# Differential attention with its look-ahead raised by one row block, and the norm weight waited for later

## The chip, the cores and the metric

The kernel runs on one core of one Trainium2 chip. The metric is the device time of one execution in microseconds, as the median of several runs.

## What is computed

The program is a chain of two model blocks over 1024 tokens of width 1024, in float32. The change lies in one stage of the second block, the differential attention over 8 heads. Cut to what matters, the reference of that stage is:

```
scale = d ** -0.5                                   # d = 64
def block(args):                                    # 128 rows of queries
    qi, i = args
    qpos = i * Q_BLOCK + jnp.arange(Q_BLOCK)
    rel = qpos[:, None] - kpos[None, :]
    bias = rel_table[t5_bucket(rel)].transpose(2, 0, 1)
    s = jnp.einsum("bqhcd,bkhcd->bhcqk", qi, k) * scale + bias[None, :, None]
    s = jnp.where(rel >= 0, s, -jnp.inf)
    p = jax.nn.softmax(s, axis=-1)
    w = p[:, :, 0] - lam * p[:, :, 1]               # two halves, c = 0 and 1
    return jnp.einsum("bhqk,bkhv->bqhv", w, v)
...
o = rmsnorm(o, subln_w) * (1.0 - lam_init)
y_b = o.reshape(b, L, DA_WIDTH) * jax.nn.silu(g)
```

## The kernel before, in words

`diff_attend` is written engine by engine. Each engine has its own instruction list, runs it strictly in order, and waits on semaphores that the others count up. A head is worked off in eight steps, one for each row block of 128 queries (`TT` = 8); causality makes row block k (128 x (k+1)) columns wide, so the steps grow from 128 to 1024 columns. Both halves (a = 0 and 1) of the differential attention are done in each step. In step k the engines do, in this order:

- TensorE: `logits(k+2)` (past the end: those of the next head), which writes the PSUM region `pS`, one slot for each half, and so waits (`masked`) until `bias` has read the block before; in the steps 4, 5 and 6 a piece of `turn_head` (a transpose of the head before); `values(k-1)`; `turn(k)`, the transposes of the combined weights W.
- VectorE (DVE): `bias(k+1)`, which for each half adds the bias, writes the result to a slot of S and takes the minimum of the row; S has two slots (`qb % 2`), so it waits (`expd`) for the exponentials of two blocks earlier; then `combine(k)`: a reciprocal (which waits for the exponentials of block k), a one-column scalar step and W. Besides it has, once in a head, `squares` (steps 6 and 1), `mean`, `gate` (step 2) and `norm` (step 3).
- ScalarE (ACT): `exps(k+1)`, the two exponentials with their row sums; `move(k)`, which brings the transposed weights from PSUM to ET; `keep(k-1)`, which scales an output block into O; in steps 4, 5 and 6 `move_head`, which brings the transposed head to YT, scaled by the norm weight `sw`; in step 0 `set_bias` of the next head, in step 1 `root`, with table loads around it.
- GpSimd (POOL) has only DMAs: for each head h it waits for all logits of head h, issues the six loads of the parts X of head h+2 (`load_parts`, two buffers), and then stores head h (`store`, after the last `move_head` of that head, which comes in step 6 of head h+1). Before the next load it waits until the store has landed. Together: the parts of head h+2 are loaded behind the store of head h-1.
- SyncE (SP) loads the norm weight, then values and gates of each head, and at the end the first tiles of the stage that follows.

Before the first step, TensorE makes the logits of blocks 0 and 1 and VectorE the minimum of block 0. At the start of the stage VectorE waits for the norm weight and scales it, and ScalarE waits for that before it does anything else.

Of the kernel before, what the change touches and what calls it, by code (L numbers as in the profile page):

```python
# [3927 lines left out]
def diff_attend(nc, tag, start, far, lam, subln, ident, flip, yT, begun, banks):  # L3928


    N = 2 * TT
    with Place(nc, tag) as pl:
        near, X, VG = start.near, start.X, start.VG
        pl.sb("ahead", [P, 2 * len(begun.ahead) * NC])
# [51 lines left out]
        with nc.Block(no_gpsimd_drain=True) as block:  # L3986
# [38 lines left out]
            @block.tensor  # L4025
            def _(pe):
                pe.sem_inc(turned, 2)
                pe.sem_inc(summed, 2)
                pe.sem_inc(h_tr, 2 * PIECES)

                def logits(h, s, qb):
                    if qb == 0:
                        pe.wait_ge(x_ld[s], (h // 2 + 1) * 6 * DMA)
                    for a in range(2):
                        n = h * N + 2 * qb + a
                        pe.wait_ge(masked, n + 1)
                        for c in range(0, (qb + 1) * P, NC):
                            k = min(NC, (qb + 1) * P - c)
                            for part in range(2):
                                mm = pe.matmul(pS[:, a, c // NC, 0:k], X[:, s, a, qb * P:(qb + 1) * P],  # L4040
                                               X[:, s, 2 + 2 * part + a, c:c + k], start=part == 0, stop=part == 1)
                        mm.then_inc(dots, 1)
                    if qb == TT - 1:
                        pe.wait_ge(dots, (h + 1) * N)
                        pe.sem_inc(logits_done, 1)

                def values(h, s, r, qb, first=False):
                    m = h * TT + qb
                    if qb == 0:
                        pe.wait_ge(v_ld[s], (r + 1) * DMA)  # L4050
                    pe.wait_ge(moved, m + 2)
                    if qb - 1 in TURN_STEPS and not first:
                        pe.wait_ge(h_mv, (h - 1) * PIECES + TURN_STEPS.index(qb - 1) + 2)
                    pe.wait_ge(kept, m + 1)
                    for c in range(qb + 1):
                        mm = pe.matmul(pO[:, qb % 2, 0:D_V], ET[:, qb % 2, c, :], VG[s][:, 0, c, :],
                                       start=c == 0, stop=c == qb)
                    mm.then_inc(summed, 1)

                def turn(h, qb):  # L4060
                    m = h * TT + qb
                    pe.wait_ge(comb, m + 3)
                    pe.wait_ge(moved, m + 1)
                    for c in range(qb + 1):
                        mm = pe.transpose(pE[:, c, :], W[:, qb % 2, c * P:(c + 1) * P], ident[:, :])
                    mm.then_inc(turned, 1)

                def turn_head(h, s, i, b):

                    pe.wait_ge(hn, h + 1)  # L4070
                    if i >= 2:
                        pe.wait_ge(h_mv, h * PIECES + i)
                    at, end = TURN_TILES[i]
                    for c in range(at, end):
                        mm = pe.transpose(pH[:, b, c - at, :], O[:, s, c, :], ident[:, :])
                    mm.then_inc(h_tr, 1)

                def body(h, s, r, first, last):
                    if first:
                        logits(h, s, 0)  # L4080
                        logits(h, s, 1)
                    for k in range(TT):
                        if k + 2 < TT:
                            logits(h, s, k + 2)
                        elif not last:
                            logits(h + 1, 1 - s, k + 2 - TT)
                        if k in TURN_STEPS and not first:
                            pe.wait_ge(kept, h * TT + k)
                            turn_head(h - 1, 1 - s, TURN_STEPS.index(k), (k - 1) % 2)
                        if k > 0:  # L4090
                            values(h, s, r, k - 1, first)
                        elif not first:
                            values(h - 1, 1 - s, r if s else r - 1, TT - 1, h == 1)
                        turn(h, k)
                        if last and k == TT - 2:
                            pe.wait_ge(masked, 2 + D_H * N)
                            begun.multiply(pe, banks, 0, range(0, 2))
                        if last and k == TT - 1:
                            begun.multiply(pe, banks, 0, range(2, HT))
                heads(pe, body)  # L4100
                values(D_H - 1, 1, (D_H - 1) // 2, TT - 1)
                begun.multiply(pe, banks, 1, range(HT))
                pe.wait_ge(kept, D_H * TT + 2)
                for i in range(PIECES):
                    turn_head(D_H - 1, 1, i, i % 2)

            @block.vector
            def _(dve):
                dve.sem_inc(masked, 2)
                dve.sem_inc(comb, 2)  # L4110
                dve.sem_inc(gat, 2)
                dve.wait_ge(w_ld, DMA)
                dve.tensor_scalar(sw[:, :], sw[:, :], 1.0 - LAM_INIT, None, ALU.mult).then_inc(sw_in, 1)

                def gate(h, s):
                    dve.wait_ge(g_ld[s], (h // 2 + 1) * DMA)
                    dve.tensor_tensor(O[:, s, :, :], O[:, s, :, :], VG[s][:, 1, :, :], ALU.mult).then_inc(gat, 1)
# [1 line left out]
                def bias(h, s, qb):  # L4119
                    w, m = (qb + 1) * P, h * TT + qb  # L4120
                    v = mx[:, qb % 4, :, :]
                    if qb == 0:
                        dve.wait_ge(b_in, 2 * (h + 1))
                    for a in range(2):
                        dve.wait_ge(dots, 2 * m + a + 1)
                        dve.wait_ge(expd, 2 * m + a + 1)
                        dve.sem_inc(passed, 1)
                        dve.tensor_tensor_reduce(S[:, qb % 2, a, 0:w], pS[:, a, :, :].rearrange("p a b -> p (a b)")[:, 0:w],  # L4128
                                                 B[:, s, L - w:L], -D_QK ** -0.5, -GONE, ALU.add, ALU.min,
                                                 v[:, a, 0:1]).then_inc(masked, 1)  # L4130

                def combine(h, qb):
                    m, w = h * TT + qb, (qb + 1) * P
                    v = mx[:, qb % 4, :, :]
                    dve.wait_ge(expd, 2 * m + 6)
                    dve.reciprocal(v[:, :, 3:4], v[:, :, 2:3]).then_inc(inv, 1)
                    dve.wait_ge(inv, 2 * m + 1)
                    dve.tensor_scalar(v[:, 1, 3:4], v[:, 1, 3:4], lam[:, :], v[:, 0, 2:3], ALU.mult, ALU.mult).then_inc(inv, 1)
                    dve.wait_ge(inv, 2 * m + 2)
                    dve.wait_ge(turned, m + 1)  # L4140
                    dve.scalar_tensor_tensor(W[:, qb % 2, 0:w], E[:, qb % 2, 1, 0:w], v[:, 1, 3:4], E[:, qb % 2, 0, 0:w],
                                             ALU.mult, ALU.add).then_inc(comb, 1)
# [20 lines left out]

                def body(h, s, r, first, last):
                    if first:
                        bias(h, s, 0)
                    for k in range(TT):
                        if k + 1 < TT:
                            bias(h, s, k + 1)
                        elif not last:  # L4170
                            bias(h + 1, 1 - s, 0)
                        combine(h, k)
                        if k == 5 and last:
                            begun.subtract(dve)
                        if k == SQUARE_STEPS[0]:
                            squares(h, s, 0)
                        if k == SQUARE_STEPS[1] and not first:
                            squares(h - 1, 1 - s, 1)
                            mean(h - 1, 1 - s)
                        if k == GATE_STEP and not first:  # L4180
                            gate(h - 1, 1 - s)
                        if k == NORM_STEP and not first:
                            norm(h - 1, 1 - s)
# [7 lines left out]
            def _(act):  # L4191
# [1 line left out]
                act.sem_inc(moved, 1)  # L4193
                act.sem_inc(kept, 2)
                act.sem_inc(h_mv, 1)
                act.wait_ge(sw_in, 1)

                def keep(h, s, qb):
                    act.wait_ge(summed, h * TT + qb + 3)
# [29 lines left out]

                def move_head(h, i, b):  # L4230
                    act.wait_ge(h_tr, (h + 2) * PIECES + i + 1)
                    if i == 0:
                        act.wait_ge(yt_free, h + 1)
                    at, end = TURN_TILES[i]
                    act.activation(YT[:, at:end, :], pH[:, b, 0:end - at, :], ACT.Copy, scale=sw[:, :]).then_inc(h_mv, 1)
# [717 lines left out]
```

## Time and profile before

| what | us |
|---|---|
| median of 3 runs | 3968.61 (3966.84 to 3976.55) |
| the profiled execution's own time | 3959.81 |
| its span, first to last instruction | 3958.1 |
| busy in the span: TensorE | 3673.8 |
| busy in the span: VectorE | 2569.7 |
| busy in the span: ScalarE | 1838.0 |

The profile is of one execution. Busy times are over the whole span, of which the attention is one stage among many; times in the rows count from the start of the span. L4040 is line 4040 of the kernel: `logits` is L4040, `bias` L4128, `combine` L4136 to L4141, `exps` L4217, `turn` L4065, `move` L4224, `values` L4056, `turn_head` L4075, `keep` L4203, `move_head` L4235, `set_bias` L4208 and L4210, the store L4009, the loads of the parts L3566 and L3569.

### The profile page before, as it was taken

The page shows a single profiled execution, that of the slowest core. Times are in us where ns is not written, and L with a number is a line of the kernel's source. Part 1 is how long each engine was busy: PE and PEld are TensorE (multiplying, and loading weights), DVE is VectorE, ACT ScalarE, POOL GpSimd, SP SyncE. Part 2 cuts the span into 40 slices and gives each one's busy share as a digit, 9 for nine tenths or more (in the row PEclk, how much of TensorE's full clock was granted, in tenths as well). Part 3 has the DMA queues.
Part 4 walks back from the last instruction along what each step waited for, and adds up shares of the span by engine and source line. Part 5 has one row for each costly group of instructions (what it writes and reads, how often), then busy time and mean ns, then how long its engine had stood idle before and what let it go on. Part 6 is the DMA issues. An engine that isn't in the chain of part 4 may idle for free. (4 is left out here: it accounts for less than half of the span.)

```text
span 3958.1 us, 53254 instructions
## 1 busy us (share of the span) xinstructions
PE 3673.8 (93%) x19688; PEld 3118.6 (79%) x19688; DVE 2569.7 (65%) x4349; ACT 1838.0 (46%) x3397; POOL 1180.2 (30%) x1132
## 2 busy tenths in 40 slices
PE   7999778888999999999999878889999999999898
PEld 6868566677888778788887767778899999999876
DVE  6679683427677666322676568877566776776666
ACT  3255555325333334421444457754546555555544
POOL 1423100132111100211245451100565665665500
PEclk9989899999999999999999999999999999999999
DMA  4322310553567575421245586865211111111064
GB/s 154 111 77 86 99 36 32 179 199 122 171 238 256 208 253 181 144 92 68 67 130 168 173 184 118 158 205 159 78 44 43 44 49 44 44 49 43 22 236 141
DMA packets 348749, 485.36 MB, mean 123 GB/s; under 512 B 45435, under 2 KB 219036, under 8 KB 344636
## 3 DMA queue, kind: packets, MB, share of 16 engines
q1 hardware_dynamic: 311580, 371.33, 29.8%
q0 software_dynamic: 34608, 106.45, 9.2%
q10 hardware_dynamic: 2304, 4.20, 0.3%
q8 instruction: 157, 2.57, 0.3%
q14 instruction: 100, 0.82, 0.1%
HBM read 337.43 MB, written 144.47 MB: 122 GB/s over the span
## 5 line engine op out<-in xcount | busy, mean ns | idle before, releaser
L119 PE MATMUL banks<-l_first_ws,l_XT 128*128 128x256 f32 x2880 | 359.6, 284 | 0.0
L119 PEld LDWEIGHTS banks<-l_first_ws,l_XT 128*128 128x128 f32 x2880 | 348.8, 192 | 0.0
L119 PE MATMUL banks<-l_XT,hg_ws 128*128 128x512 f32 x1440 | 344.3, 395 | 0.0
L119 PEld LDWEIGHTS banks<-l_XT,hg_ws 128*128 128x128 f32 x1440 | 267.5, 189 | 52.8
L4608 DVE TENSOR_TENSOR hg_DD<-hg_Q,hg_DD 128x256 f32<-128x256 f32 x224 | 204.5, 913 | 73.4 <-ACT hg_DD L4681 73.3
L4755 POOL TENSOR_TENSOR hg_DD<-hg_BB 128x256 f32<-128x256 f32 x224 | 174.2, 778 | 259.2 <-PE banks L4508 133.5
L119 PE MATMUL even_bank<-l_first_ws,l_XT 128*128 128x512 f32 x888 | 206.2, 390 | 3.2 <-PEq L909 1.9
L119 PE MATMUL even_bank<-even_ws,l_XT 128*128 128x512 f32 x876 | 204.4, 390 | 0.0
L119 PEld LDWEIGHTS even_bank<-l_first_ws,l_XT 128*128 128x128 f32 x888 | 166.2, 188 | 40.8 <-issue 6.0
L119 PEld LDWEIGHTS even_bank<-even_ws,l_XT 128*128 128x128 f32 x876 | 163.9, 188 | 34.0
L119 PE MATMUL am_g_acc<-l_XT,am_ws 128*128 128x512 f32 x768 | 176.1, 392 | 0.0
L4756 POOL TENSOR_TENSOR hg_DD<-hg_BB 128x256 f32<-128x256 f32 x224 | 170.6, 762 | 0.0
L119 PEld LDWEIGHTS am_g_acc<-l_XT,am_ws 128*128 128x128 f32 x768 | 144.2, 188 | 32.3 <-issue 0.8
L119 PE MATMUL down_acc<-down_first_split 128*128 128x512 f32 x696 | 162.7, 392 | 3.3 <-PEq L1494 3.3
L4608 DVE TENSOR_TENSOR hg_DD<-hg_KK,hg_DD 128x256 f32<-128x256 f32 x224 | 165.5, 739 | 0.0
L119 PEld LDWEIGHTS down_acc<-down_first_split 128*128 128x128 f32 x696 | 131.7, 189 | 31.3 <-issue 3.7
L4723 ACT ACTIVATE hg_junk<-banks 128x128 f32<-128x128 f32 x128 | 35.5, 277 | 226.8 <-DVE hg_O L4625 226.8
L4508 PE MATMUL banks<-hg_DD 128*128 128x128 f32 x896 | 120.1, 277 | 13.6 <-DVE hg_AT L4562 10.3
L3146 ACT ACTIVATE even_stage<-even_bank 128x512 f32<-128x512 f32 x48 | 28.7, 598 | 218.6 <-PE even_bank L119 218.6
L4508 PEld LDWEIGHTS banks<-hg_DD 128*128 128x128 f32 x896 | 114.4, 194 | 17.9 <-DVE hg_DD L4608 7.4
L4040 PE MATMUL banks<-da_first_X 128*128 128x512 f32 (+3 forms) x384 | 96.2, 390 | 32.7 <-DVE da_mx L4128 27.4
L4681 ACT ACTIVATE hg_DD<-hg_DD 128x1024 f32<-128x1024 f32 x112 | 118.4, 1057 | 12.2 <-POOL hg_DD L4756 11.7
(741 smaller groups left out, 9261.2 us busy)
## 6 DMA issues: line engine op xcount, KB each, us to landing
l_first_raw<-in_odd_w_in SPq DMA_DIRECT2D x64, 512.0 KB, 5.5
l_first_raw<-in_even_w_in SPq DMA_DIRECT2D x16, 1024.0 KB, 5.4
l_room_tiles<-hidden SPq DMA_DIRECT2D x63, 256.0 KB, 6.7
da_first_X<-q_k_hi POOLq DMA_DIRECT2D x24, 512.0 KB, 7.7
da_first_X<-q_k_lo POOLq DMA_DIRECT2D x24, 512.0 KB, 13.4
l_room_tiles<-y_even SPq DMA_DIRECT2D x45, 256.0 KB, 6.2
ffn_y<-in_w_ffn_down SPq DMA_DIRECT2D x22, 512.0 KB, 4.6
weight_sums_w_ffn_down<-ffn_y SPq DMA_DIRECT2D x11, 1024.0 KB, 4.2
```

What stands on the lines that cost most here:

```text
L119: mm = pe.matmul(out, lhs(p, k), rhs(q, k), start=start and i == 0, stop=stop and i == n - 1, skip_group_check=skip)
L3146: act.activation(stage[:, i % B, :], bank[:, i % B, :], chunks[i // G][2]).then_inc(moved, 1)
L4040: mm = pe.matmul(pS[:, a, c // NC, 0:k], X[:, s, a, qb * P:(qb + 1) * P], X[:, s, 2 + 2 * part + a, c:c + k], start=part == 0, stop=part == 1)
L4508: mm = pe.matmul(pA[:, u % 2, i * P:(i + 1) * P], DD[:, buf(n, l), 0, i, :], DD[:, buf(n, l), 1, i, :], start=True, stop=True, skip_group_ ...
L4608: last = dve.tensor_tensor(d, sides(x[:, s, :], h)[:, :, e, :, u, :], d, ALU.mult)
L4681: act.activation(d, d, ACT.Exp).then_inc(es, 1)
L4723: act.activation(junk[:, j % 2, :], pO[:, j % 2, 0:R_D], ACT.Square, accum_out=hs[:, sb, 0, j:j + 1]).then_inc(sqd, 1)
L4755: pool.tensor_tensor(factors(n, j, 1)[:, :, :, 1 - e, :], b[:, :, :, 1 - e, :], mid, ALU.subtract)
L4756: last = pool.tensor_tensor(factors(n, j, 0)[:, :, :, e, :], mid, b[:, :, :, e, :], ALU.subtract)
```

## The change

The look-ahead becomes a number, `AHEAD` = 2. VectorE makes `bias(k+2)` in step k in place of `bias(k+1)`, and TensorE `logits(k+3)` in place of `logits(k+2)`; ahead of the first step there are two minima and three blocks of logits. Where this passes the end of a head, it goes on with the first blocks of the next. The number of slots of S and of `pS` is as before. VectorE's wait for the norm weight and the step that scales it move from the start of the stage into step 3 of the first head, behind `combine`; ScalarE's wait for it moves to the first `move_head`.

```diff
     N = 2 * TT
+    AHEAD = 2
+    WEIGHT_STEP = 3
...
                 def body(h, s, r, first, last):
                     if first:
-                        logits(h, s, 0)
-                        logits(h, s, 1)
+                        for k in range(AHEAD + 1):
+                            logits(h, s, k)
                     for k in range(TT):
-                        if k + 2 < TT:
-                            logits(h, s, k + 2)
+                        if k + AHEAD + 1 < TT:
+                            logits(h, s, k + AHEAD + 1)
                         elif not last:
-                            logits(h + 1, 1 - s, k + 2 - TT)
+                            logits(h + 1, 1 - s, k + AHEAD + 1 - TT)
...
                 dve.sem_inc(gat, 2)
-                dve.wait_ge(w_ld, DMA)
-                dve.tensor_scalar(sw[:, :], sw[:, :], 1.0 - LAM_INIT, None, ALU.mult).then_inc(sw_in, 1)
-
...
                 def body(h, s, r, first, last):
                     if first:
-                        bias(h, s, 0)
+                        for k in range(AHEAD):
+                            bias(h, s, k)
                     for k in range(TT):
-                        if k + 1 < TT:
-                            bias(h, s, k + 1)
+                        if k + AHEAD < TT:
+                            bias(h, s, k + AHEAD)
                         elif not last:
-                            bias(h + 1, 1 - s, 0)
+                            bias(h + 1, 1 - s, k + AHEAD - TT)
                         combine(h, k)
+                        if k == WEIGHT_STEP and first:
+                            dve.wait_ge(w_ld, DMA)
+                            dve.tensor_scalar(sw[:, :], sw[:, :], 1.0 - LAM_INIT, None, ALU.mult).then_inc(sw_in, 1)
...
                 act.sem_inc(h_mv, 1)
-                act.wait_ge(sw_in, 1)
...
                 def move_head(h, i, b):
                     act.wait_ge(h_tr, (h + 2) * PIECES + i + 1)
+                    if (h, i) == (0, 0):
+                        act.wait_ge(sw_in, 1)
```

## Rows read from the trace of the kernel before

**Rows 1.** Busy time by windows, one for each head: columns as its second line says.

```profile
core 0: us, PE busy (x) PEld busy (x) DVE busy (x) ACT busy (x) POOL busy (x), PEclk, DMA share, GB/s
...
2460.40:2491.50 31.10, 24.93 (x161) 21.47 (x160) 26.28 (x64) 23.69 (x55) 4.15 (x7) 0.95 0.82 153
...
2522.20:2552.30 30.10, 26.12 (x165) 22.95 (x164) 26.10 (x64) 24.12 (x57) 4.14 (x7) 0.89 0.87 158
...
sum 184.30, PE 151.86 PEld 131.84 DVE 157.07 ACT 143.99 POOL 20.73; mean PE 25.31 PEld 21.97 DVE 26.18 ACT 24.00 POOL 3.46
```

**Rows 2.** Waits in 2374 to 2636: us in total, times, longest.

```profile
ACT da_ET L4224 <- PE banks L4065: 50.5, 37, 3.4
...
DVE da_mx L4136 <- ACT da_E L4217: 11.8, 19, 1.0
DVE da_junk L4147 <- ACT da_O L4203: 10.8, 8, 6.9
...
DVE da_S L4128 <- PE banks L4040: 9.0, 12, 0.9
...
DVE da_S L4128 <- ACT da_E L4217: 0.9, 4, 0.3
```

**Rows 3.** Time line of POOL and PEld, and issue-to-landing times of the parts' last piece.

```profile
2433.06 0.58 POOL L4009 DMA_DIRECT2D y_even<-da_YT  x1 [34.92 <-ACT da_YT L4235]
...
L3569 POOL DMA_DIRECT2D da_first_X<-q_k_lo x1: 642/642/642, 2439.5 to 2439.5; - x1
DMA to landing us min/median/max: 14.6/15.6/16.7
...
2555.21 0.58 POOL L4009 DMA_DIRECT2D y_even<-da_YT  x1 [22.93 <-ACT da_YT L4235]
...
2562.83 0.62 POOL L3569 DMA_DIRECT2D da_first_X<-q_k_lo  x1
...
DMA to landing us min/median/max: 16.3/17.5/18.6
...
2581.51 0.52 PEld L4040 LDWEIGHTS banks<-da_first_X 128*128 128x128 f32 x4 [0.34 <-DMA da_first_X<-q_k_lo]
```

**Rows 4.** Time line, steps 5 and 6 of head 2: start, us, instruction, idle before.

```profile
2454.03 1.02 DVE L4141 SCALAR_TENSOR_TENSOR da_W<-da_E,da_mx 128x768 f32<-128x768 f32 x1
...
2455.34 0.52 PE L4075 MATMUL banks<-ident,da_O 128*128 128x128 f32 x3 [0.30 <-PE banks L4040]
2455.56 1.04 ACT L4217 ACTIVATE da_E<-da_S,da_mx 128x896 f32<-128x896 f32 x1
...
2457.39 0.64 PE L4040 MATMUL banks<-da_first_X 128*128 128x128 f32 x4
...
2457.67 0.81 ACT L4224 ACTIVATE da_ET<-banks 128x768 f32<-128x768 f32 x1 [0.98 <-PE banks L4065]
...
2463.19 0.58 POOL L4009 DMA_DIRECT2D y_even<-da_YT  x1 [23.07 <-ACT da_YT L4235]
```

**Rows 5.** Time line, start of the stage.

```profile
2373.46 1.09 PE L4040 MATMUL banks<-da_first_X 128*128 128x128 f32 x4 [5.07 <-DVEq L4109]
...
2375.03 0.84 ACT L4208 ACTIVATE da_B<-dif_far 128x768 f32<-128x768 f32 x1 [6.00 <-DVE da_sw L4113]
```

**Rows 6.** Instructions of three VectorE lines: duration ns min/median/max, first and last start, forms.

```profile
L4128 DVE CUSTOM_DVE_ANT_0 da_S<-banks,da_B x128: 291/754/1225, 2376.4 to 2613.9; 128x128 f32<-128x128 f32 x16, 128x256 f32<-128x256 f32 x16, 128x384 f32<-128x384 f32 x16, 128x512 f32<-128x512 f32 x16
...
L4138 DVE TENSOR_SCALAR da_mx<-da_mx,dif_lam x64: 272/273/275, 2379.2 to 2618.3; 128x1 f32<-128x1 f32 x64
...
L4141 DVE SCALAR_TENSOR_TENSOR da_W<-da_E,da_mx x64: 350/818/1286, 2379.5 to 2618.6; 128x128 f32<-128x128 f32 x8, 128x256 f32<-128x256 f32 x8, 128x384 f32<-128x384 f32 x8, 128x512 f32<-128x512 f32 x8
```

**Rows 7.** Time line, from step 7 of head 2 to step 1 of head 3.

```profile
2462.01 1.28 DVE L4141 SCALAR_TENSOR_TENSOR da_W<-da_E,da_mx 128x1024 f32<-128x1024 f32 x1
...
2467.35 0.17 DVE L4136 RECIPROCAL da_mx<-da_mx 128x2 f32<-128x2 f32 x1 [0.71 <-ACT da_E L4217]
```

**Rows 8.** Windows of 2 us inside head 2: columns as in rows 1.

```profile
2440.00:2442.00 2.00, 0.38 (x2) 0.34 (x3) 1.49 (x5) 1.98 (x7) 0.12 (x1) 1.00 1.31 203
...
2444.00:2446.00 2.00, 1.98 (x8) 1.48 (x7) 1.96 (x6) 1.99 (x6) 0.00 (x0) 0.50 1.32 204
```

## The prediction

> **What bounds the kernel now.** I read the split of the span by windows first, then the waits, then the time line of one head. Only one stage is touched, the differential attention, eight heads from 2373 to 2633 us. In six heads of it [rows 1] VectorE is busy 26.2 of 30.7 us on average, TensorE 25.3, ScalarE 24.0. So no engine is full, VectorE is nearest to it, and all the change could win in a head is VectorE's 4.5 idle us. The waits name what that idle time is [rows 2]: the reciprocal that opens `combine` waits for the exponentials (11.8 us in 19 places), `bias` waits for logits (9.0 us in 12), the squares wait for `keep` (10.8, of which 6.9 once, in the tail).
>
> A fourth resource shows only in the DMA rows. The parts of head h+2 are issued by POOL behind the store of head h-1, so a store starts a chain. After the first such store at 2433.06 the last of six pieces was issued at 2439.5 and landed 16.7 us later, at 2456.2: 23.1 us after the store [rows 3]. The logits of head 3 that need it began at 2457.39 [rows 4], 1.2 us later. For head 7 the store was at 2555.21, the landing at 2562.83 + 18.6 = 2581.4 (26.2 us), and the weight load for the logits waited 0.34 us for it [rows 3]. Five heads (3 to 7) are loaded this way; the three between lie between these two. So the parts arrive just in time.
>
> **The change part by part.**
>
> *The start.* DVE and ACT no longer wait for the norm weight. TensorE's first logits start at 2373.46, just released by DVE's opening increment, so the engines enter the stage at about 2373.4; `set_bias` starts at 2375.03, released by the scaled weight [rows 5]. It can start at 2373.4: **-1.6 us**. The long wait in the table is mostly the end of the stage before. The weight's tensor_scalar moves into step 3 of head 0; like the other one-column one it takes at most 0.27 us [rows 6]: +0.2. ScalarE's wait for it stands before the first `move_head`, in head 1, over 20 us later: nothing. It could cost something only if the load came later than that. The load's place in SP's queue is unchanged.
>
> *Logits one block earlier.* `pS` still has one slot for each half, so `logits(k+3)` waits for `bias(k+2)` as `logits(k+2)` waited for `bias(k+1)`. The count of instructions is the same. What moves is the work around it on TensorE's in-order queue: `logits(h+1, 0)`, with its wait for the parts of head h+1, now stands in step 5, ahead of `turn_head`, `values(4)` and `turn(5)`, instead of in step 6. The transfer does not move, since its store comes in step 6 of the head before, behind `move_head`. So what is late next is the landing. From the landing the new chain to the next store is: the logits 0.64 by their row; then, as in step 5 now, from `turn_head` at 2455.34 to the `move` at 2457.67, 2.33; then `move`, exponentials and `move_head`, to the store issue at 2463.19, 5.52 [rows 4]. Sum 8.5. The period of this loop is 8.5 plus 23.1 for the first and 26.2 for the last head, 24.2 in the mean of the five: 31.6 to 34.7, mean 32.7. Now a head takes 30.7 [rows 1]: +2.0 each. Matmuls overlap the start of the next ones, so the chain is a little long; I take 1.8 each, **9.0 for five heads**. From below, this is nothing, if TensorE reaches that place later than the data anyway (see the rivals); from above it is 14, if all five meet the last one's 26.2 less 1.2 (32.7 + 0.8 against 30.7).
>
> *Minima one block earlier.* S has two slots and keeps them. `bias(k+2)` writes the slot that `exps(k)` reads, so it waits for `exps(k)`. Now `bias(k+1)` stands between `combine(k-1)` and the wait of `combine(k)`; it covers up to two reductions of 1.2 us [rows 6]. The change takes this cover away: the wait for `exps(k)` comes first. Queued behind it on VectorE is `combine(k)`, and for that TensorE's turn and ScalarE's move wait. Step 6: after W of block 5 (2454.03 + 1.02 = 2455.05) VectorE would go straight to `bias(h+1, 0)`, which needs the exponentials of block 6. The second of the two, from 2455.56, ends at 2456.60, and the read of its accumulator comes behind it: 1.6 to 1.7 after W [rows 4]. Against that only the first, narrow reduction (0.29 at 128 columns [rows 6]) is left to do, so it idles about 1.6 in all. Step 1: W of block 7 ends at 2463.29, the exponentials of block 1 are done at 2467.35 [rows 7], 4.1 later, the first half some 0.5 before (an estimate by width from the 1.04 of 896 columns in [rows 4]). In between VectorE has `bias(2)` (twice 0.56, by width between the ends in [rows 6]) and `combine(0)` (0.17 + 0.27 + 0.35 and gaps): 1.8. It idles 1.7. Step 3: the exponentials stand behind `root` and its two table loads; I put what is left of the wait at 0.7, as the reciprocal's in [rows 7]. Together 4.0, where the named waits now come to 3.2 a head ((11.8 + 9.0 + 0.9 + 10.8 - 6.9) / 8, [rows 2]). **+0.85 a head** where the transfer does not set the pace; where it does, this lies within its wait. From both sides: -3.2 if every wait goes, +2 if none of the old ones goes. I take the middle because [rows 4] and [rows 7] put both arrival times where I need them. The Trainium skill ("Perfetto Trace Analysis", section "Optimization Strategy") says that the same gap repeating on the engine that should be saturated can mean too few buffers for the next tile. By that rule, looking ahead without a third S makes the gap rather than closing it; by it alone the sum would be seven times 0.85 less the start, +4.5; by the rows of the loads it is more. The trace of before cannot show it, since its VectorE hardly waits for S.
>
> *Sum.* -1.6 + 0.2, head 0 nothing (it has no arrival and no square, gate or norm work; 1 either way), +0.85 for head 1, +9.0 for the five loaded heads; the last head nothing, since it has no next head to start and its tail stays: **+8.5 us**, 0.2%. The profiled execution took 3959.8 (span 3958.1 and 1.7 around it): 3968.3. The median of the three runs is 8.8 above that execution, so for a median I say 3968.6 + 8.5 = **3977**. The likeliest case's own range is +4 to +14: 3973 to 3983.
>
> **The rivals.**
>
> *The transfer stays hidden* (0.25). If TensorE arrives at step 5 only when the parts are there, because VectorE's new waits delay it or because the transfer is quicker, only the S waits and the start remain: -1.4 + 7 x (0 to 0.85), so -1 to +5, say 3970. For it: TensorE's logits wait for `bias`, so VectorE's new waits of 4.0 a head delay TensorE too, and 2 of them ahead of step 5 would cover the parts. Against it: the period would have to exceed the loop's 31.6 to 34.7. The Trainium skill ("DMA: Bandwidth & Descriptors", section "Measured" under Bandwidth) gives 341 GB/s for transfers of 1 MB; by an estimate from that figure the six half-megabyte pieces take 9 us, and this rival would hold. The rows have 16.7 to 18.6 for the last piece alone [rows 3], and they decide.
>
> *TensorE's clock falls on the chain* (0.20; this one is slower). In 2440 to 2442 TensorE was busy 0.38 of 2 us, and in 2444 to 2446 the granted clock was 0.50, the 1.2 GHz level [rows 8]. Once in each head it does this. Where it lands in step 2 or 3 the head takes 30.1, where it lands in step 4 31.1 [rows 1]: a price of 1.0. The new wait for the parts adds idle time of 1 to 2 us in step 5, straight ahead of the chain to the store, some 3 us of which are matmuls (0.64 and 2.33 above); at half the clock up to 3 more. If it falls there in every head from 3 on, five times 1.5 to 2 come on top, between the two prices: +16 to +19, 3986; at the whole price +24. It decides from the point where the wait in step 5 is as long as that pause, 1.6 us.
>
> *The waits go* (0.07; faster). If the earlier minima let ScalarE run ahead so that `exps(k)` is done before `bias(k+2)` comes, the 11.8 and 9.0 us vanish with the start's 1.4: -22, 3946. Against it: `exps(k)` starts behind `move(k-2)`, which waits for TensorE's turn, not for the minimum (50.5 us of ScalarE's waits in the stage are for turns [rows 2]).
>
> *The rest* (0.48) is the forecast, about a quarter of it beyond the bound for slower.
>
> **How the numbers follow.** A measurement of this kernel tells about 0.3% (12 us) from no change. Faster: 0.07. Slower: the clock case 0.20 and 0.12 of the forecast, 0.32. Same: 0.36 + 0.25 = 0.61. The range takes in the hidden transfer with a few us for the unknown head 0 (-6) and the clock case nearly whole (+24): 3962 to 3993. Outside stay the faster case and the far tail of the clock case.
>
> **What would show it.** In the profile after: weight loads or matmuls of L4040's logits waiting for the DMA of the parts 1 to 3 us in each of heads 3 to 7 (now 0.3 in all); `bias` waiting for `exps` some 3 us a head (now 0.9 in the stage [rows 2]), the reciprocal and the wait for logits near nothing; store to store 31.5 to 33; the stage's start 1.6 earlier. Wrong, if the parts' wait is absent, if VectorE's idle time in a head falls below 4 us, or if the time moves outside this stage.

## The result and the profile after

The changed kernel takes 3981.51 us (median of 12 runs) where the kernel before takes 3968.08 beside it: a ratio of 1.0035, 95% interval 1.0027 to 1.0043. It is slower by 13.4 us, where 8.5 were forecast. That is a little more than the 12 that I took for the bound between no change (chance 0.61) and slower (0.32).

The two profiled executions stand further apart than the medians (3989.3 and 3959.8). Of these 29.5 us, 12.7 arise ahead of the stage, in code that the change doesn't touch: the first logits come at 2386.14, against 2373.46 [rows 5], and in the profiles of the experiments they come anywhere from 2376.9 to 2389.7. So what follows is measured inside the stage, from its first logits to the first product of the stage behind it that follows the last transposes: 260.5 us before, 274.8 after. It falls into three parts: up to the first store of a head 59.6 and 59.8, from there to the sixth store (the five loaded heads) 153.9 and 167.3, and the rest 47.0 and 47.7. The loss lies in the five loaded heads.

The busy times of the page, after:

```profile
PE 3696.4 (93%) x19688; PEld 3135.5 (79%) x19688; DVE 2572.2 (65%) x4349; ACT 1838.0 (46%) x3397; POOL 1177.8 (30%) x1132
```

VectorE and ScalarE do what they did; nothing was added to their work. The windows after, for heads 1, 3 and 4, each from the minimum of its first block to that of the next head (columns as in [rows 1]):

```profile
core 0: us, PE busy (x) PEld busy (x) DVE busy (x) ACT busy (x) POOL busy (x), PEclk, DMA share, GB/s
2408.40:2439.70 31.30, 25.78 (x167) 21.96 (x165) 25.96 (x64) 23.33 (x55) 0.00 (x0) 0.95 0.71 121
2471.07:2502.68 31.61, 24.62 (x156) 21.00 (x156) 26.09 (x64) 24.24 (x57) 4.15 (x7) 0.94 0.81 150
2502.68:2537.09 34.41, 26.92 (x163) 23.21 (x161) 26.08 (x64) 24.62 (x57) 4.14 (x7) 0.90 0.76 139
```

VectorE is still busy for 26 us, but the head has grown from 30.1 to 31.1 [rows 1] to between 31.3 and 34.4; its idle time went from 4.5 to as much as 8.3. Where it went, the waits of the stage after say (us in total, times, longest):

```profile
ACT da_ET L4226 <- PE banks L4067: 70.1, 39, 3.9
...
DVE da_S L4127 <- ACT da_E L4219: 26.7, 18, 3.1
...
PEld banks L4042 <- DMA da_first_X<-q_k_lo: 10.3, 5, 3.4
...
DVE da_junk L4146 <- ACT da_O L4205: 6.6, 1, 6.6
...
DVE da_S L4127 <- PE banks L4042: 5.3, 5, 2.2
```

Against [rows 2], the reciprocal's wait for exponentials fell from 11.8 to 1.2, and the wait for logits from 9.0 to 5.3. In their place the minimum waits for the exponentials that free its slot of S (0.9 before), and the logits wait for the DMA of the parts, five times. The turns come later too: ScalarE's wait for them rose from 50.5 to 70.1.

### The profile page after: what moved, and what is told of

It reads as the page before. It is cut to its first block and busy times, and to the rows that moved or that the text cites. A ratio compares the mean times of both kernels' runs of the same rounds, so it can differ in the third digit from the quotient of the medians.

```text
span 3987.5 us, 53260 instructions
## 1 busy us (share of the span) xinstructions
PE 3696.4 (93%) x19688; PEld 3135.5 (79%) x19688; DVE 2572.2 (65%) x4349; ACT 1838.0 (46%) x3397; POOL 1177.8 (30%) x1132
## 3 DMA queue, kind: packets, MB, share of 16 engines
q1 hardware_dynamic: 311580, 371.33, 29.5%
## 5 line engine op out<-in xcount | busy, mean ns | idle before, releaser
L119 PEld LDWEIGHTS down_acc<-down_first_split 128*128 128x128 f32 x696 | 131.7, 189 | 31.3 <-issue 3.7
L4512 PE MATMUL banks<-hg_DD 128*128 128x128 f32 x896 | 121.8, 280 | 13.0 <-DVE hg_AT L4566 10.3
L4127 DVE CUSTOM_DVE_ANT_0 da_S<-banks,da_B 128x256 f32<-128x256 f32 (+7 forms) x128 | 93.0, 755 | 52.0 <-ACT da_E L4219 26.7
```

Of the source, the lines that this page charges most:

```text
L119: mm = pe.matmul(out, lhs(p, k), rhs(q, k), start=start and i == 0, stop=stop and i == n - 1, skip_group_check=skip)
L4512: mm = pe.matmul(pA[:, u % 2, i * P:(i + 1) * P], DD[:, buf(n, l), 0, i, :], DD[:, buf(n, l), 1, i, :], start=True, stop=True, skip_group_ ...
```

## The experiments

My theory: the logits of the next head now stand on TensorE's queue at a place that comes before the parts land, all that stands behind them waits with them, and so a head lasts as long as the loop store, load, landing, store. Rivals: the wait for S alone makes the loss; or the wait for the parts does so only through TensorE's clock, which falls in it. All runs in one table; heads are the five intervals from store to store:

| run | heads, us | their sum | stage | ratio to before |
|---|---|---|---|---|
| before | 30.1 31.7 30.2 30.2 31.8 | 153.9 | 260.5 | 1 |
| after | 31.6 34.1 34.6 31.7 35.2 | 167.3 | 274.8 | 1.0035 [1.0027, 1.0043] |
| e1 | 31.3 31.5 31.4 31.2 31.4 | 156.7 | 265.1 | 1.0023 [1.0013, 1.0034] |
| e2 | 33.7 32.9 32.5 33.5 35.0 | 167.4 | 273.3 | 1.0042 [1.0030, 1.0055] |
| e3 | 30.0 30.1 30.0 29.8 30.0 | 149.8 | 254.6 | 0.9988 [0.9980, 0.9997] |
| e4 | 30.1 30.2 30.2 29.9 31.8 | 152.2 | 257.4 | 0.9999 [0.9990, 1.0008] |
| e5 | 32.1 31.6 37.2 31.7 37.2 | 169.7 | 278.0 | 1.0047 [1.0035, 1.0059] |
| e6 | 31.3 31.5 31.4 31.1 31.3 | 156.7 | 264.0 | 1.0015 [1.0006, 1.0023] |
| e7 | 31.4 31.3 31.3 31.3 31.6 | 157.0 | 266.4 | 1.0028 [1.0016, 1.0040] |
| e8 | 30.1 30.2 31.7 30.1 31.8 | 153.9 | 255.2 | 0.9992 [0.9983, 1.0001] |
| e9 | 34.1 34.3 34.1 34.0 34.0 | 170.5 | 277.8 | 1.0058 [1.0045, 1.0071] |
| e10 | 30.0 30.1 30.0 29.8 29.9 | 149.7 | 255.3 | 1.0007 [0.9996, 1.0018] |
| e11 | 31.9 32.0 31.8 31.8 35.6 | 163.1 | 271.7 | 1.0032 [1.0021, 1.0042] |

**e1 and e6: parts loaded ahead of the store.** POOL issues the loads of head h+3 before it waits for the store of head h, so a load no longer hangs on a store.

```diff
-                for h in range(D_H):
+                def load(h):
                     if h + 2 < D_H:
                         pool.wait_ge(logits_done, h + 1)
                         start.load_parts(pool, h + 2)
+                load(0)
+                for h in range(D_H):
+                    load(h + 1)
                     store(h)
```

> The changed kernel, with one difference: POOL issues the loads of the parts of head h+2 as soon as the logits of head h are done, ahead of the store of head h-1 instead of behind it. Stage time is from the first logits to the first product of the next stage: 260.5 us before, 274.8 after the change. Theory (arrival of the parts, in step 5, sets the pace of heads 3 to 7; the wait for S costs 0.85 a head besides): no wait of logits for the parts, all heads near the 31.3 us of heads 1 and 2, stage 264, time 0.1% over the kernel before. Rival 1 (the wait for S alone): the stage stays near 274, time 0.35% over. Rival 2 (TensorE's clock falls on the chain to the store, whatever the parts do): some heads stay at 34, stage 269 or more.

> The changed kernel with early loads of the parts, once more (its stage was 265.1 us, yet its median 0.23% over the kernel before, more than the 0.1% expected). Theory: stage 263 to 267 again, heads near 31.3, time 0.1 to 0.2% over. If the stage comes out near 270, the early loads give less than the first profile showed.

The long heads are gone in both, and all five last 31.1 to 31.5. No wait of logits for the parts is left in the list; the wait for S is, in the waits of e6:

```profile
DVE da_S L4131 <- ACT da_E L4223: 20.9, 16, 1.6
```

So the loop through the store makes 10.6 of the 13.4 us (167.3 - 156.7). The other 2.8, or 0.6 a head, are what the wait for S costs, net of the waits that the change took away. TensorE's clock is not what is left: in both runs some of these heads have a mean granted clock of 1.00 and some of 0.95, and both kinds last 31.1 to 31.5. By the ratios the two leave +9 and +6 us against before, which their stages (+4.6, +3.5) explain only in part; the intervals of these ratios reach some 4 us to either side.

**e2: a third slot for S.** Block m writes slot m % 3; the third slot lies in a tensor that the next stage's loads fill, whose last two wait for the exponentials.

```diff
...
-                        dve.wait_ge(expd, 2 * m + a + 1)
+                        dve.wait_ge(expd, max(1, 2 * m + a - 1))
...
-                        dve.tensor_tensor_reduce(S[:, qb % 2, a, 0:w], pS[:, a, :, :].rearrange("p a b -> p (a b)")[:, 0:w],
+                        dve.tensor_tensor_reduce(slot(m, a, w), pS[:, a, :, :].rearrange("p a b -> p (a b)")[:, 0:w],
...
```

> The changed kernel with a third slot of S, so that the minimum of block k+2 waits for the exponentials of block k-1 and not of block k (the slot lies where tiles of the next stage are loaded, and the last two of those five pairs of loads wait for the last exponentials). Theory: VectorE's waits for S (26.7 us in the stage) go, but heads 3 to 7 still wait for the parts in step 5, so only heads 1 and 2 get shorter (31.3 to about 29.5), stage 270, time 0.25% over the kernel before. Rival 1 (S alone): all heads near 29, stage under 258, faster than before.

The wait for S falls from 26.7 us to 1.1, and nothing is won: the heads last 32.5 to 35.0. The waits of e2:

```profile
DVE da_mx L4141 <- ACT da_E L4225: 17.9, 16, 2.7
...
PEld banks L4048 <- DMA da_first_X<-q_k_lo: 15.7, 5, 4.3
```

TensorE comes to its logits earlier and waits longer for the parts, 15.7 us in place of 10.3. Its stage took 273.3 us, some more than the 270 that I had put down. This falsifies the rival that the wait for S alone makes the loss, and it bears on the rule of the Trainium skill that the prediction weighed ("Perfetto Trace Analysis", "Optimization Strategy": the same gap repeating can mean too few buffers). The gap did repeat and more slots did remove it, but 1.0042 shows no gain as long as the transfer sets the pace.

**e3: the third slot and the early parts together.** The edits of e1 and e2.

> Both at once: third slot of S and early loads of the parts, the rest as in the changed kernel. Theory: neither wait is left; VectorE's 27.4 us of work in a head and short gaps remain, heads of 28.5 to 29.5 us, stage 248 to 252, time 0.2 to 0.3% under the kernel before. If either of the two were no cause, this would come out as the one of the two runs that removes the true cause does. If TensorE or ScalarE takes over as the bound, heads stay over 30.

The heads fall to 30.0 and the stage to 254.6, short of what I expected. Its ratio is the lowest here: 3963.0 us, 0.12% faster than before, though the interval of e8's 0.9992 overlaps its own. A head is only 0.8 shorter than before on average. The reciprocal's wait for the exponentials, 11.8 before and 1.2 in the changed kernel, is back, in the waits of e3:

```profile
DVE da_mx L4145 <- ACT da_E L4229: 13.7, 16, 1.6
```

The clock differs as well: over the five heads its mean is 1.00 in e3 and 0.93 before. Two heads of e4 (the next run) also ran at 1.00 and lasted 30.1 and 30.2, against 30.0 here. So most of the 0.8 is that the two long heads of before are absent; what the look-ahead itself wins at a full clock is 0.1 to 0.3 a head.

**e4: the early parts on the kernel before.** The edit of e1 on the other kernel.

> The kernel before with early loads of the parts alone. Theory: there the parts land 0.2 to 2.2 us ahead of their use (one wait of 0.34), so moving them earlier gives nothing: stage 260 to 261, same time. Rival: if the arrival already held the kernel before, the stage gets shorter by 2 us or more.

No difference (0.9999). So the arrival of the parts did not hold the kernel before; its place in step 6 left it just enough room. The stage's 257.4 is under the 260 to 261 that I had put. Of the 3.2 us against before, 1.5 lie ahead of the first store and 1.7 in the five heads, above all in the second, which takes 30.2 in place of 31.7 and has a mean granted clock of 1.00 in place of 0.95. Such heads move: in e8, which has the queues of before, the third is the long one instead of the second.

**e5: the changed kernel again.** No edit.

> The changed kernel itself once more, for what differs from one execution to the next: the stage, 274.8 us in its first profile, by the theory 270 to 277 (five heads of 31.6 to 35 us by the arrivals, two of 31.3), with waits of the logits for the parts in all five; time 0.3 to 0.4% over the kernel before. If TensorE's clock made the long heads (34 us) of the first profile, they may stand at other heads now.

The ratio repeats (1.0047). The five waits for the parts are 1.58, 0.94, 4.57, 1.25 and 5.18 here, and the heads with the longest two last 37.2, over the 35 that I had put, as the stage's 278.0 is over the 277. The parts came 26.7 and 27.3 us after the store there. In the first of the two the store landed 4.0 us after its issue in place of 2.9, and the last load took 19.1 us from issue to landing; in the second the store took 2.9, GpSimd paused 1.2 us between two of the loads, and the last load took 19.6. In the other three heads it took 16.8 to 17.3. Why the loads took longer was not settled.

**e7: the logits behind the turn.** In step 5 alone, `logits(h+1, 0)` moves behind `turn_head`, `values` and `turn`; the loads stay behind the store.

```diff
-                        elif not last:
+                        elif not last and k > TT - AHEAD - 1:
                             logits(h + 1, 1 - s, k + AHEAD + 1 - TT)
...
                         turn(h, k)
+                        if not last and k == TT - AHEAD - 1:
+                            logits(h + 1, 1 - s, 0)
```

> The changed kernel with one difference on TensorE: in step 5 the first logits of the next head stand behind the turn of block 5 and not ahead of it; loads, S and the other steps as changed. Theory (not the arrival as such, but what is queued behind the waiting logits on TensorE, makes the loss): the parts still land at the same distance from the store, TensorE may still wait for them, but values and turn of step 5 go first, so the heads fall to 31 to 31.6 us, stage 264 to 267, time 0.1 to 0.2% over the kernel before. Rival (the landing itself is the bound wherever the logits stand): no change against the changed kernel, stage 272 to 276.

The parts are loaded as late as in the changed kernel, yet the long heads are gone and 0.7 us of waiting for the parts is left. It is not the landing as such that costs, but what is queued behind the instruction that waits for it. The heads and the stage show this; the ratio, 1.0028, does not, since its interval overlaps that of the changed kernel.

**e8: the norm weight alone.** `AHEAD = 1`, the rest of the change kept.

> The kernel before with the later wait for the norm weight alone (look-ahead of one as before). Theory: the start is 1.6 to 1.9 us shorter and nothing else moves: first minimum 1.05 us behind the first logits (2.9 before), stage 258 to 259.5, same time. Rival: the wait was hidden by something else, the stage stays at 260.5.

The first minimum comes 0.98 us after the first logits. The stage, 255.2 us, is shorter than expected by more than the weight can give: 4.0 of the 5.3 us against before lie ahead of the first store, 1.3 behind the sixth, and the five heads together are as before. The interval of the ratio includes 1.

**e9 and e11: TensorE kept busy in the wait.** Ahead of the wait for the parts, 16 (e9) or 6 (e11) products of the identity are written to a region of `pS` that the logits then overwrite. The edit of e9:

```diff
                     if qb == 0:
+                        if h >= 3:
+                            pe.wait_ge(masked, h * N + 1)
+                            for _ in range(16):
+                                pe.matmul(pS[:, 0, 0, 0:P], ident[:, :], ident[:, :], start=True, stop=True)
                         pe.wait_ge(x_ld[s], (h // 2 + 1) * 6 * DMA)
```

> The changed kernel with added work: ahead of the wait for the parts of heads 3 to 7, TensorE does 16 products of the identity with itself, 128 columns wide, into the slot of pS that the logits then overwrite (their result is not used). They take about 2.2 us and fill most of the wait of 1 to 5 us; everything else is as changed. Theory with the clock (the long heads of 34 to 37 us come from TensorE's clock falling in or after the wait for the parts, on the chain from the landing to the next store): the clock stays at full there, heads of 31.6 to 33 us, stage 267 to 272. Theory of the arrival alone (the long heads come from the landing by itself): no better than the changed kernel's 275 to 278, or longer by what the added products cost where the wait is short.

> As the run with 16 added products in the wait, with 6. The 16 took 3.7 us instead of the 2.2 expected, longer than the wait, and made every head 34.0 to 34.3; the clock was full after them. 6 take about 1.4 us, less than or about the wait. Theory with the clock: full clock on the chain behind the wait, a short wait for the parts left, heads of 31.6 to 32.7 us (landing at 23 to 24 us behind the store plus the chain of 8.5), none over 33.5, stage 266 to 271. Theory of the arrival alone: long heads of 34 to 37 as in both executions of the changed kernel, stage 273 to 278.

In e9 the products took 3.74 us and outlasted the wait (0.3 us of it is left in all), so they cost more than the clock can give back: all heads 34.0 to 34.3, the chains behind them at a granted clock of 1.00. In e11 they took 1.50; each shows as two matmuls in the rows. Time line of TensorE in e11, first head 3, then head 7:

```profile
2463.32 1.50 PE L4038 MATMUL banks<-ident 128*128 128x128 f32 x12
2464.68 0.66 PE L4046 MATMUL banks<-da_first_X 128*128 128x128 f32 x4
2465.18 0.51 PE L4081 MATMUL banks<-ident,da_O 128*128 128x128 f32 x3
2465.53 1.28 PE L4062 MATMUL banks<-da_first_VG,da_ET 128*128 128x128 f32 x10
...
2594.24 0.67 PE L4046 MATMUL banks<-da_first_X 128*128 128x128 f32 x4 [1.98 <-DMA da_first_X<-q_k_lo]
2594.73 0.85 PE L4081 MATMUL banks<-ident,da_O 128*128 128x128 f32 x3
2595.38 2.34 PE L4062 MATMUL banks<-da_first_VG,da_ET 128*128 128x128 f32 x10
```

And windows of e11 over the `values` of both (columns as above):

```profile
2466.00:2468.00 2.00, 2.00 (x20) 1.98 (x18) 1.07 (x7) 1.49 (x3) 0.00 (x0) 1.00 0.02 5
2596.00:2598.00 2.00, 2.00 (x12) 2.00 (x11) 1.97 (x3) 0.00 (x0) 0.00 (x0) 0.50 0.98 361
```

In head 3 the logits follow the products without idle time, the clock stays at 1.00 (2.4 GHz) and ten matmuls of `values` take 1.28 us. In head 7 the parts came 1.98 us after the products ended; behind that idle time the clock is 0.50 (1.2 GHz), and the same ten take 2.34. Four heads last 31.8 to 32.0 with work added, and only the one with idle time left lasts 35.6, over the 33.5 that I had put as the most. Of these 3.7 us more, 1.6 lie in the chain from the logits to the next store (9.97 against 8.33 in head 3), the other 2 ahead of it, where the parts came later. e2 shows the same without added work: behind waits of 2.82 and 2.72 us two of its chains took 9.98 and 10.01 at a mean clock of 0.83, and behind one of 3.31, where the clock stayed at 1.00, 8.35. So the fall of the clock is part of the long heads, the later landing the other part, and the length of the wait alone does not tell whether the clock falls. The medians (1.0032, and 1.0035 and 1.0047 for the changed kernel) are too close to show it by themselves.

**e10: e3 with the turn ahead of the values.** On TensorE, `turn(k)` moves ahead of `values(k-1)`, so that ScalarE gets its turns earlier.

```diff
+                        turn(h, k)
                         if k > 0:
                             values(h, s, r, k - 1, first)
                         elif not first:
                             values(h - 1, 1 - s, r if s else r - 1, TT - 1, h == 1)
-                        turn(h, k)
```

> Third slot of S and early loads as in the run that had both (heads of 30.0 us, where the reciprocal still waits for the exponentials, 13.7 us in all), and on TensorE the turn of block k ahead of the values of block k-1. If what is left is the chain combine, turn, move, exponentials, with the values queued ahead of the turn, ScalarE's waits for the turn (50.5 us) and the reciprocal's fall, heads of 29 us, stage 246 to 249, time 0.3% under the kernel before. If the turn now waits for W while the values could have run, heads stay at 30 or more.

The waits of e10 (in e3 the second and third were 50.5 and 13.7, and the first is not in its list):

```profile
PEld banks L4077 <- DVE da_W L4150: 31.8, 39, 4.2
ACT da_ET L4236 <- PE banks L4077: 30.6, 21, 2.5
...
DVE da_mx L4145 <- ACT da_E L4229: 7.5, 10, 1.0
```

Those two waits fall by more than a third, and the heads stay at 30.0. As in the second case of the expectation, the turn now waits for W, 31.8 us in 39 places: the edit put one wait in the place of another. So the run doesn't tell whether the chain from `combine` to the exponentials holds the head. What does was not found.

## Why the prediction was right, and where its size was off

**The start: right.** After, set_bias, logits and the first minimum:

```profile
2385.78 0.84 ACT L4210 ACTIVATE da_B<-dif_far 128x768 f32<-128x768 f32 x1 [4.04 <-PEq L3639]
...
2386.14 1.09 PE L4042 MATMUL banks<-da_first_X 128*128 128x128 f32 x4 [5.03 <-DVEq L4111]
...
2387.15 0.29 DVE L4127 CUSTOM_DVE_ANT_0 da_S<-banks,da_B 128x128 f32<-128x128 f32 x1 [9.13 <-ACT da_B L4212]
```

`set_bias` starts before the logits, where it started 1.57 after them [rows 5], and the first minimum follows the logits by 1.0 in place of 2.9 (2376.4 [rows 6] less 2373.46): -1.9, against -1.6 forecast.

**Minima: right in place and size.** After, VectorE's minima of blocks 3 and 5 of head 2 and the two of the next head's first block:

```profile
2449.93 0.69 DVE L4127 CUSTOM_DVE_ANT_0 da_S<-banks,da_B 128x512 f32<-128x512 f32 x1 [1.65 <-ACT da_E L4219]
...
2458.37 0.96 DVE L4127 CUSTOM_DVE_ANT_0 da_S<-banks,da_B 128x768 f32<-128x768 f32 x1 [0.82 <-issue]
...
2471.07 0.29 DVE L4127 CUSTOM_DVE_ANT_0 da_S<-banks,da_B 128x128 f32<-128x128 f32 x1 [1.25 <-ACT da_E L4219]
...
2471.97 0.29 DVE L4127 CUSTOM_DVE_ANT_0 da_S<-banks,da_B 128x128 f32<-128x128 f32 x1 [0.60 <-issue]
```

Step 1 waits 1.65 (forecast 1.7), step 3 0.82 (0.7), step 6 1.25 and 0.60 (1.6). For 0.82 and 0.60 the rows name no releaser; I put them down to the exponentials too, since ScalarE's read of their sum ended 0.17 us ahead of the minimum both times (at 2458.20 and 2471.80), as it did for the 1.65 (2449.76). Alone, as in e1, e6 and e7, the change in the minima makes a head some 0.6 longer; I said 0.85, and that it would lie within the wait for the parts where that sets the pace.

**The arrival of the parts: right in place, in mechanism and in the landing.** Time lines after: the stores, and the weight loads of the logits in step 5 with their wait:

```profile
2445.89 0.58 POOL L4011 DMA_DIRECT2D y_even<-da_YT  x1 [37.51 <-ACT da_YT L4239]
...
2469.14 0.52 PEld L4042 LDWEIGHTS banks<-da_first_X 128*128 128x128 f32 x4 [1.09 <-DMA da_first_X<-q_k_lo]
...
2477.48 0.58 POOL L4011 DMA_DIRECT2D y_even<-da_YT  x1 [24.55 <-ACT da_YT L4239]
...
2501.62 0.52 PEld L4042 LDWEIGHTS banks<-da_first_X 128*128 128x128 f32 x4 [1.95 <-DMA da_first_X<-q_k_lo]
...
2511.61 0.58 POOL L4011 DMA_DIRECT2D y_even<-da_YT  x1 [27.09 <-ACT da_YT L4239]
...
2536.27 0.46 PEld L4042 LDWEIGHTS banks<-da_first_X 128*128 128x128 f32 x2 [2.58 <-DMA da_first_X<-q_k_lo]
...
2546.24 0.58 POOL L4011 DMA_DIRECT2D y_even<-da_YT  x1 [26.51 <-ACT da_YT L4239]
...
2569.62 0.52 PEld L4042 LDWEIGHTS banks<-da_first_X 128*128 128x128 f32 x4 [1.31 <-DMA da_first_X<-q_k_lo]
...
2577.98 0.58 POOL L4011 DMA_DIRECT2D y_even<-da_YT  x1 [24.69 <-ACT da_YT L4239]
...
2603.45 0.52 PEld L4042 LDWEIGHTS banks<-da_first_X 128*128 128x128 f32 x4 [3.40 <-DMA da_first_X<-q_k_lo]
...
2613.19 0.58 POOL L4011 DMA_DIRECT2D y_even<-da_YT  x1 [26.96 <-ACT da_YT L4239]
```

Read it as a loop. From a store to the landing pass 23.3, 24.1, 24.7, 23.4 and 25.5 us, in the mean 24.2, as forecast. That the mean is met this closely is in part luck: in e5 it is 24.9, in e2 23.9. From the landing to the next store pass 8.3, 10.0, 10.0, 8.4 and 9.7. The two sum to the interval of the stores, and e1 and e7, which open the loop at either end, show that it sets it.

**The term that was mis-sized: the chain from landing to store, 8.5 less 0.2, with the clock left out of it.** Windows after, over the five chains (columns as above):

```profile
2469.14:2477.48 8.34, 7.51 (x58) 6.80 (x59) 5.99 (x17) 8.18 (x19) 0.00 (x0) 1.00 0.12 28
2501.62:2511.61 9.99, 9.19 (x58) 8.39 (x59) 5.31 (x16) 7.32 (x17) 0.00 (x1) 0.83 0.06 14
2536.27:2546.24 9.97, 9.16 (x58) 8.38 (x59) 5.29 (x16) 6.70 (x17) 0.00 (x0) 0.83 0.04 10
2569.62:2577.98 8.36, 7.76 (x58) 6.82 (x59) 5.80 (x17) 7.98 (x18) 0.00 (x1) 1.00 0.11 27
2603.45:2613.19 9.74, 9.14 (x58) 8.37 (x59) 5.28 (x16) 5.87 (x15) 0.00 (x1) 0.82 0.42 152
```

Each has the same 58 matmuls. Two take 8.34 and 8.36 at a full clock: there the forecast's 8.3 is right. The three behind the waits of 1.95, 2.58 and 3.40 have a mean granted clock of 0.82 or 0.83, TensorE is busy some 1.5 us longer with the same work, and they take 1.4 to 1.6 us more than the other two, 4.6 together. So the clock makes nearly the whole error: 9.0 + 4.6, and 0.2 because even the full-clock chains are a little over 8.3, less 0.4 because the five heads of before took 30.8 and not 30.7, come to the 13.4 measured. I had the clock as a rival that excludes the forecast; it joined it, in three heads of five, at the low end of its price of 1.5 to 2. The condition that I gave it, a wait as long as 1.6 us, fits the five waits here but not the one of 3.31 in e2. Of the signs, store to store came out at the 31.5 to 33 that I gave in two heads and above it in three, and the wait for logits is 5.3 and not near nothing. Around the five heads the first two came out at +0.2 (forecast -0.6) and the rest at +0.7 (forecast 0).

**The rivals.** The hidden transfer: absent, with five waits of 1.1 to 3.4; e1 and e6 show its heads once the transfer is made early. The clock: true in part, as told. The waits go: no, since ScalarE's wait for turns rose. Time outside the stage: the medians differ by 13.4, the stages by 14.3, so the change shows no loss there. In each of the eleven experiments, though, the ratio stands 1 to 8 us above what the difference of the stages gives (in e10 the stage is 5.2 shorter and the ratio makes +2.8). Every stage here comes from one execution, that of before too, and whether its 260.5 is on the long side or something outside the stage differs was not settled.

## What to carry to other kernels

On an engine that runs its list in order, work ahead by one step moves a wait as well as the work: ask which instructions now stand behind it, and whether what they release (here a store) starts the very transfer that is waited for. A buffer and a transfer that are both just in time have to be relieved together; a third slot alone gave 1.0042 and early loads alone 1.0015 to 1.0023, both together 0.9988. Even so the gain on the kernel before is 0.12%: work ahead by one step is worth little where the waits that it takes away come back at another place. When a wait is added ahead of a chain of matmuls, cost the chain at the half clock also, as a term of the forecast and not as a rival to it.

## What the runs showed of the hardware that was not expected

With 1.5 us of useless products added to TensorE heads were shorter (31.8 to 32.0 in e11, against 34.1, 34.6 and 35.2 in three of the changed kernel). Some 1.6 us of that is the chain, which ran at 2.4 GHz (8.3 us) where idle time of 2 to 3.4 us had been followed by the 1.2 GHz level (9.7 to 10.0); the rest is parts that landed sooner, which the products need not have caused. The six loads of the parts, 3.1 MB, took 19.8 us from the first issue at 2449.36 to the landing at 2469.14, or 159 GB/s; the Trainium skill ("DMA: Bandwidth & Descriptors", "Measured" under Bandwidth) gives 341 GB/s for transfers of 1 MB, and these loads had less than half of it. The two are not measured alike: the page counts the busy span of the transfer alone, and these 19.8 us contain the issues and other loads (202 GB/s in all on this core). The same store landed in 2.9 us in most heads and in up to 4.0 in some; the cause stayed open.
